# Sliding-attention keys and values projected at the mixer's entry, and one group's value product moved ahead of the second query tile

## The edit

The unit of the sliding window's keys and values (`SWKV`) moves from ninth to third place. Its two tiles are formed in `enter`, among the first transposes of token half 1, into the unused banks 1 and 3 of `Y`; ScalarE splits its weights in two halves during the norms. The transposes of the two pieces of half 1 no longer stand inside `token_pair`. Later in the mixer the value product of job A goes ahead of query tile 1, the first tile of `LRU_G` goes ahead of the turned output of job A, and ScalarE runs the exponentials of job B ahead of the copy of query tile 1.

```diff
-IN_ORDER = ((DV, 0), (DV, 1), (LRU_X, 0), (DQ, 0), (DK, 0), (DQ, 1), (DK, 1), (SWQ, 0), (SWKV, 0), (LRU_G, 0))
+IN_ORDER = ((DV, 0), (DV, 1), (SWKV, 0), (LRU_X, 0), (DQ, 0), (DK, 0), (DQ, 1), (DK, 1), (SWQ, 0), (LRU_G, 0))
...
+            def window_tile(s, t, product, steps):
+                w, level = ((whi, 0), (whi, 1), (wlo, 0))[product]
+                k = cols(stage_unit(s, U_SWKV), w)
+                for kt in steps:
+                    mm = nc.tensor.matmul(bank(Y, 2 * t + 1, 0, UC), xT[:, kt, level, t * P:t * P + P], k[:, kt, :],
+                                          start=product == kt == 0, stop=product == 2 and kt == KT - 1)
+                return mm
...
-                token_pair(s, 0, first_signal, pieces)
+                if s % 3 != 1:
+                    token_pair(s, 0, first_signal, pieces)
+                    turn(s, 1, 1)
+                    token_pair(s, 1, first_signal)
+                    return
+                token_pair(s, 0, first_signal)
+                pe.wait_ge(window_hi, s // 3 + 1)
+                turn_piece(s, 0)
+                window_tile(s, 0, 0, range(4))
+                turn_piece(s, 1)
+                pe.wait_ge(hi_ready, stage_unit(s, U_SWKV) + 1)
+                window_tile(s, 0, 0, range(4, KT))
                 turn(s, 1, 1)
+                window_tile(s, 0, 1, range(KT))
                 token_pair(s, 1, first_signal)
+                for product in range(2):
+                    window_tile(s, 1, product, range(KT))
+                pe.wait_ge(lo_ready, stage_unit(s, U_SWKV) + 1)
+                window_tile(s, 0, 2, range(KT)).then_inc(first_tile, 1)
+                window_tile(s, 1, 2, range(KT)).then_inc(unit_used, 1)
...
                 turn_weights(l, JOB_A)
                 scores(l, JOB_B)
+                values(l, JOB_A)
                 in_tile(U_SWQ, 1)
-                values(l, JOB_A)
-                in_tile(U_SWKV, 0)
-                in_tile(U_SWKV, 1)
+                in_tile(U_LRU_G, 0)
                 turn_output(l, JOB_A)
-                in_tile(U_LRU_G, 0)
                 turn_keys(l)
...
                     if t:
                         turned_hi(s, 0, 1)
+                        if s % 3 == 1:
+                            window_split(s, 0)
                     for h in range(2):
                         square_x(s, t, h)
                     norm_root(s, t, PRE)
+                    if t and s % 3 == 1:
+                        window_split(s, 1)
...
-                sp(2)
                 values_copy(0)
                 sp(3)
                 values_copy(1)
                 sp(4)
+                tile(U_SWKV, 0)
+                tile(U_SWKV, 1)
                 tile(U_LRU_X, 0)
...
                 sp(10)
+                exps(JOB_B, lambda: square_output(JOB_A))
                 tile(U_SWQ, 1)
-                exps(JOB_B, lambda: square_output(JOB_A))
-                tile(U_SWKV, 0)
-                tile(U_SWKV, 1)
-                output_hi(JOB_A)
                 sp(11)
                 tile(U_LRU_G, 0)
+                output_hi(JOB_A)
                 keys_copy()
```

More of the change, by code:

```diff
@@ L42 @@
 COLUMN = {LRU_X: 0, LRU_G: 256, SWQ: 512, SWKV: 768, DQ: 1024, DK: 1536, DV: 2048}
-IN_ORDER = ((DV, 0), (DV, 1), (LRU_X, 0), (DQ, 0), (DK, 0), (DQ, 1), (DK, 1), (SWQ, 0), (SWKV, 0), (LRU_G, 0))
+IN_ORDER = ((DV, 0), (DV, 1), (SWKV, 0), (LRU_X, 0), (DQ, 0), (DK, 0), (DQ, 1), (DK, 1), (SWQ, 0), (LRU_G, 0))
 IN_UNITS = len(IN_ORDER)
-U_LRU_X, U_DQ0, U_DK0, U_DQ1, U_DK1, U_SWQ, U_SWKV, U_LRU_G = range(2, 10)
+U_SWKV, U_LRU_X, U_DQ0, U_DK0, U_DQ1, U_DK1, U_SWQ, U_LRU_G = range(2, 10)
 WIDE = (U_LRU_X, U_DQ0, U_DK0, U_DQ1, U_DK1)
@@ L97, in tile_number @@
 def tile_number(l, u, t):
-    return 2 * (l * (IN_UNITS - U_LRU_X) + u - U_LRU_X) + t
+    return 2 * (l * (IN_UNITS - U_SWKV) + u - U_SWKV) + t
 def lambda_start(l):
@@ L212, in program @@
         xs_piece, piece_turned, piece_hi = sem("xs_piece"), sem("piece_turned"), sem("piece_hi")
+        window_hi = sem("window_hi")
         tok_first, tok_tanh, tok_hid, tok_turned = (sem(n) for n in ("tok_first", "tok_tanh", "tok_hid", "tok_turned"))
@@ L661, in scores @@
                     pe.wait_ge(values_copied, NT * l + NT)
+                    wait_tile_copied(pe, l, U_SWKV, 1)
                 elif j == JOB_B:
@@ L761, in in_tile @@
                             continue
[L762 to L765, removed]
+                        products = (h[:, kt, part], xT[:, kt, 0, :]), (h[:, kt, part], xT[:, kt, 1, :]), (o[:, kt, part], xT[:, kt, 0, :])
                         for n, (stat, mov) in enumerate(products):
@@ L856, in split, with window_split @@
                 A.activation(whi[:, k % RING, :], raw[:, k % RING, :], ACT.Copy).then_inc(hi_ready, 1)
+            def window_split(s, h):
+                k, part = stage_unit(s, U_SWKV), slice(1024 * h, 1024 * h + 1024)
+                if h == 0:
+                    act.wait_ge(raw_loaded[k % RING], (k // RING + 1) * 16)
+                    act.wait_ge(unit_used, k - RING + 1)
+                A.activation(whi[:, k % RING, part], raw[:, k % RING, part], ACT.Copy).then_inc(hi_ready if h else window_hi, 1)
             def split_first(h):
@@ L1020, in tile @@
                         wait_tile_copied(act, l, U_DK1, 1)
-                    src = bank(UP, t, 0, S)
+                    src = bank(Y, 2 * t + 1, 0, UC) if u == U_SWKV else bank(UP, t, 0, S)
                     if u == U_SWKV:
```

## The program it belongs to

```python
h = rms_norm(x, mix_norm_pre[l])
proj = h @ w_in[l]                       # 1024 -> 2560
lru_x, lru_g, sq, sk, sv, dq, dk, dv = jnp.split(proj, list(IN_OFFSETS), axis=-1)
y_lru = rglru_mixer(lru_x, lru_g, ...)   # causal convolution, gates, scan
y_swa = swa_mixer(sq, sk, sv, ...)       # sliding window: 4 query heads, 2 key heads of 64
y_diff = diff_mixer(dq, dk, dv, ...)     # softmax minus lambda times softmax, 4 heads
y = jnp.concatenate([y_lru, y_swa, y_diff], axis=-1) @ w_out[l]
x = x + rms_norm(y, mix_norm_post[l])
```

## The kernel as it stood

| what | value |
|---|---|
| median of 3 runs | 955.08 us (954.95 to 955.37) |
| profiled execution: its own time, its span | 955.43 us, 953.6 us |
| TensorE matmuls busy | 941.5 us (99%) |
| VectorE busy | 678.1 us (71%) |
| ScalarE busy | 527.8 us (55%) |
| chain that ended last | TensorE 90%, VectorE 6%, ScalarE 2% |

### Its profile

One profiled execution on the slowest core, in us unless ns is written; L12 is line 12 of the kernel. 1 busy time (PEld: TensorE's weight loads), 2 busy tenths in 40 slices (PEclk: granted clock), 3 DMA queues, 4 the chain that ended last, 5 costly groups with the idle time before them and its releaser, 6 DMA issues.

```text
span 953.6 us, 12898 instructions
## 1 busy us (share of the span) xinstructions
PE 941.5 (99%) x5185; PEld 814.8 (85%) x5185; DVE 678.1 (71%) x1001; ACT 527.8 (55%) x704; POOL 25.1 (3%) x44
## 2 busy tenths in 40 slices
PE   8999999999999999999999999999999999999997
PEld 8888888888987888888888888888889888888886
DVE  6966867788788856656788666657878887665654
ACT  6645544558776645445565454445697575544442
POOL 0400000000000012000000000000000000000000
PEclk9999999999999999999999999999999999999999
DMA  9688566467424767655466656555553356565541
GB/s 306 213 260 285 177 195 203 133 197 235 143 89 149 261 208 204 202 191 181 156 209 221 206 182 206 187 179 198 194 180 133 112 198 200 194 202 177 189 164 45
DMA packets 131914, 180.29 MB, mean 189 GB/s; under 512 B 4120, under 2 KB 115368, under 8 KB 131856
## 3 DMA queue, kind: packets, MB, share of 16 engines
q1 hardware_dynamic: 129504, 175.65, 56.2%
q0 software_dynamic: 2192, 3.76, 1.8%
q10 hardware_dynamic: 160, 0.07, 0.0%
HBM read 178.40 MB, written 2.63 MB: 190 GB/s over the span
## 4 chain that ended last, share of the span: by engine, by line
PE 90%; DVE 6%; ACT 2%; issue 1%; DVEq 0%
PE UP L436 31%; PE Y L463 25%; PE UP L441 16%; PE UP L754 4%; PE Y L451 4%; PE UP L759 2%; DVE wlo L1178 1%; PE UP L767 1%; PE Y L517 1%; PE Y L510 1%; PE Y L512 1%; ACT junk L873 1%; DVE logit L1484 1%; PE UP L475 1%; PE Y L533 0%
## 5 line engine op out<-in xcount | busy, mean ns | idle before, releaser
L1178 DVE TENSOR_TENSOR wlo<-raw,whi 128x2048 fp32r<-128x2048 f32 x152 | 347.9, 2291 | 122.8 <-ACT whi L856 122.8
L856 ACT ACTIVATE whi<-raw 128x2048 fp32r<-128x2048 f32 x159 | 304.0, 1913 | 93.7 <-DMA raw<-in_ffn_w_gate 69.9
L436 PE MATMUL UP<-xT,whi 128*128 128x512 f32 x1280 | 304.9, 391 | 0.0
L436 PEld LDWEIGHTS UP<-xT,whi 128*128 128x128 f32 x1280 | 237.5, 188 | 47.4
L463 PE MATMUL Y<-whi,yT 128*128 128x512 f32 x736 | 206.6, 392 | 0.0
L441 PEld LDWEIGHTS UP<-xT,wlo 128*128 128x128 f32 x1280 | 164.1, 191 | 6.2
L441 PE MATMUL UP<-xT,wlo 128*128 128x256 f32 x1280 | 166.1, 283 | 0.0
L463 PEld LDWEIGHTS Y<-whi,yT 128*128 128x128 f32 x736 | 135.2, 188 | 25.6
L463 PE MATMUL Y<-wlo,yT 128*128 128x512 f32 x368 | 113.7, 390 | 0.0
L968 ACT ACTIVATE gate_small<-UP 128x512 f32<-128x512 f32 x40 | 23.8, 596 | 108.5 <-PE UP L441 108.5
L463 PEld LDWEIGHTS Y<-wlo,yT 128*128 128x128 f32 x368 | 69.1, 188 | 14.8
(11 more groups left out here) (224 smaller groups left out, 885.2 us busy)
## 6 DMA issues: line engine op xcount, KB each, us to landing
raw<-in_ffn_w_up SPq DMA_DIRECT2D x44, 1024.0 KB, 5.3
raw<-in_ffn_w_down SPq DMA_DIRECT2D x44, 1024.0 KB, 5.0
raw<-in_ffn_w_gate SPq DMA_DIRECT2D x43, 1024.0 KB, 5.3
raw<-in_w_in SPq DMA_DIRECT2D x20, 1024.0 KB, 5.3
raw<-in_w_out SPq DMA_DIRECT2D x8, 1024.0 KB, 4.9
gains<-in_ffn_norm_post SPq DMA_DIRECT2D x4, 512.0 KB, 6.7
shift_scratch<-shift_rows POOLq DMA_DIRECT2D x1, 1536.0 KB, 12.3
gains<-in_ffn_norm_pre SPq DMA_DIRECT2D x3, 512.0 KB, 6.0
```

Of the source, the lines that this page charges most:

```text
L436: nc.tensor.matmul(bank(UP, b + c), h[:, kt, c * P:c * P + P], xT[:, kt, :, :].rearrange("p h s -> p (h s)"), start=kt == 0, stop=False, s ...
L856: A.activation(whi[:, k % RING, :], raw[:, k % RING, :], ACT.Copy).then_inc(hi_ready, 1)
L1178: V.tensor_tensor(wlo[:, k % RING, :], raw[:, k % RING, :], whi[:, k % RING, :].bitcast(F32), ALU.subtract).then_inc(lo_ready, 1)
```

## Measured

Change in run time: +0.84%.

| | before | after |
|---|---|---|
| median of 6 runs | 955.18 us (954.95 to 955.51) | 963.17 us (961.99 to 965.26) |
| ratio, 95% interval | | 1.0084 (1.0074 to 1.0094) |
| profiled execution: its own time, its span | 955.43 us, 953.6 us | 965.26 us, 963.4 us |
| TensorE / VectorE / ScalarE busy | 941.5 / 678.1 / 527.8 us | 947.1 / 678.4 / 529.1 us |

What follows compares the result with a forecast made beforehand. The prediction took TensorE to bound the kernel, with VectorE's chain level behind the window tiles. Per layer +5.8 work, -0.4 entry wait, -1.9 earlier chain gave +3.5 us; two layers +7, 955.1 to 962.1 us, range 959.0 to 964.3.

Steps and rivals of the forecast that it cites:

- The tiles covered VectorE's chain, and both were level: Behind the second group's scores: two window tiles, 5.8 us of TensorE work, covered VectorE's chain; TensorE arrived only 0.18 us early.
- At the entry +5.8 us of work, less 0.4 of a wait: Mixer entry, per layer: the moved tiles add 5.8 us of TensorE work; the 0.39 us wait for weighted x vanishes.
- The exponentials ahead of query tile 1 bring VectorE's chain 1.9 us forward: Later mixer: exponentials start near 247.0, not 249.03, so VectorE's chain starts 1.9 us earlier relative to the scores, length unchanged.
- +3.5 us per layer: Sum for each of two layers: +5.8 work put ahead, -0.4 entry wait, -1.9 earlier chain.
- Waits before the first group's output, its low part and the second group's output: After the moved tiles' old place: new TensorE waits expected before these three; no size given for each.

## Review

### Why the prediction was right

The forecast was 962.1 us, 7 us slower; 963.17 was measured, 8.0 us slower.

**Main cause.** The change moves 5.7 us of TensorE work per layer, the two key and value tiles of the sliding window, from a place where TensorE was covering VectorE to the mixer's entry, where TensorE is the bound. At the entry the work costs its length; at the old place nothing is saved, since VectorE's own list (the norm of the first head group's output, the softmax weights of the second, the low part of the first group's output, two weight splits, the window's logits, another split, the second norm) sets when the second group's output is ready. From its first step, a reduce, to that output this list took 19.78 us in layer 1, before and after the change alike. The clearest number: with those tiles nearly left out where they stood, the kernel before took 958.67 us against 955.58, although TensorE had some 11 us less to do, and TensorE waited 5.28 us for the first group's output instead.

**"The tiles covered VectorE's chain, and both were level": right.** In the kernel before, TensorE reached the second group's output 0.18 us before VectorE delivered it. After the change TensorE waits 0.83 us for the first group's output and 1.46 us for its low part. With 3.6 us of useless matmuls per layer put into the waits the change took 963.71 us, no more than its own 963.17 by the spread of the runs.

**"At the entry +5.8 us of work, less 0.4 of a wait": right.** From the last down unit's second half of the feed-forward stage to the end of the second group's scores the chain of waits takes 52.94 us before (192.59 to 245.53) and 58.15 after (194.33 to 252.48), +5.2. The wait of 0.39 us is gone.

**"The exponentials ahead of query tile 1 bring VectorE's chain 1.9 us forward": right.** VectorE idles 1.79 us ahead of that chain, where it idled 3.61. With the tiles at the entry and the later part of the change undone (this order, and the first tile of `LRU_G`, the recurrent unit's gate, ahead of the first group's turned output) the kernel took 969.23 us. With this order alone, and the tiles in their old place, it took 954.85 beside 955.58 for the kernel before, since there TensorE is the bound.

**"+3.5 us per layer": right for layer 1 and too small for layer 2.** Between two fixed points the layers took 3.37 and 4.59 us more. The term that was left out is TensorE's clock: in the profiled execution the granted clock behind the two new waits was 0.50 for 3.4 us in layer 1 and 6.8 us in layer 2. With the waits filled by useless matmuls, the clock stayed at 1.00 and both layers took 3.4 more. The executions of the change agree: the fastest, 961.99 us, has a mean clock of 0.998, as the kernel before, and the slowest, 965.26, one of 0.991; 1.7 us of the latter lie ahead of the first mixer, for the most part in the wait for the first weights. The clock does not account for every difference between executions, though: with the waits filled all four had a mean clock of 0.999 and took 962.70 to 964.62 us. Why the medians of the change and of the kernel with filled waits lie 8.0 and 8.1 us above the kernel before, and not twice 3.4, is not shown.

**"Waits before the first group's output, its low part and the second group's output": two of three came.** The third was used up by the lower clock: TensorE, at half its rate for a while, came to the second group's output just as VectorE had it in layer 1, and 0.3 us after that in layer 2. With the clock held up by added matmuls in the first two waits, 13 more, 1.7 us, fitted in there.

### What to carry to other kernels

An engine that is busy for 99% of the span may still be covering another engine's chain in some stretch. Before work of the busy engine is moved out of a stretch, follow the other engine's list through that stretch: the work is free there as long as that list is longer. Moving it to a stretch without such a chain costs its full length and wins only the waits that it fills, here 0.4 us for 5.7.

Both lists have to become shorter together. The reordering that starts VectorE's chain 1.8 us earlier was worth 0.4 us per layer alone, too little for the medians to show. Together with the new place of the first `LRU_G` tile it was worth 2.8 to 3.0 once TensorE was no longer the bound.

### What the runs showed of the hardware

The waits that brought the clock down were short: 0.83 and 1.46 us, with eight transposes between them. Behind them the granted clock was 0.50, that is 1.2 GHz, and eight score matmuls took 2.00 us where the same line took 1.06 at 2.4 GHz. With 17 useless matmuls in these two waits, and 13 in a third, the clock stayed at 1.00. The two layers run the same instructions and had the same waits, but a mean clock of 0.95 and 0.91 over 36 us; the fastest of the six executions has a mean clock of 0.998 over its whole length, as the kernel before. A longer wait did not lower it further: with a single wait of 5.51 us in each layer, in the kernel with the later part of the change undone, the mean over 36 us was again 0.95 and 0.91. The Trainium skill, in "TensorE: Matmul & The Clock Gate", Part 1, gives these two levels and says that the chip sets the level by how busy TensorE was lately. The traces here agree, with 0.50 in the dips behind the waits, and 1.00 over the same stretch once the waits were filled.

In this kernel the dip cost time only where TensorE became the bound through it. In layer 1 its slower stretch fell into time in which it would have waited anyway, and the layer took 3.37 us more, as with the clock held up. In layer 2 the longer dip delayed the second group's values and cost 1.2 us; there VectorE's second reduce waits 0.68 us for the squares of these values, and in layer 1 it doesn't:

```profile
745.46 0.69 DVE L1561 TENSOR_REDUCE sm<-junk 128x4 f32<-128x512 f32 x1 [0.68 <-ACT junk L1093]
```
